# Index scores in 64 rows: the products with the keys' low half of two heads, issued in turn into different PSUM banks

## The chip, the cores and the metric

One core of one Trainium2 chip runs the whole program. The metric is the time of one execution in microseconds, on the device; several executions are made and their median is taken. A profiled execution has its own time, and its span runs from the first to the last instruction.

## The reference

Two residual layers on 512 tokens of width 1024: a sparse attention whose keys are chosen by an indexer, and a dilated attention. The change touches only the indexer's scores in the first layer:

```python
iq = rotary(iq.reshape(B_, S, A_IDX_HEADS, A_IDX_DIM), pos)      # 16 heads of 64
ik = rotary(ik.reshape(B_, S, 1, A_IDX_DIM), pos)[:, :, 0]       # one key of 64 for all heads
iw = iw * (A_IDX_HEADS ** -0.5 * A_IDX_DIM ** -0.5)
rel = jax.nn.relu(jnp.einsum('bqhd,bsd->bqsh', iqb, ik))
score = jnp.einsum('bqsh,bqh->bqs', rel, iwb).astype(jnp.float32)
score = jnp.where(causal, score, -jnp.inf)
_, sel = lax.top_k(score, top_k)                                 # 128 of up to 512 keys
```

Blocks of 128 queries are taken one after another. The first block has only 128 keys before it, all of which are chosen, so the kernel makes scores for query blocks 1, 2 and 3 only, against 256, 384 and 512 keys.

## The kernel before

Every float32 operand of TensorE is split into a high part, rounded to the matmul's type, and a low part, the rest. A product of two such operands is normally three matmuls: high by high, high by low, low by high.

**Index queries.** The 16 index heads come as eight tiles of two heads (`IDX_TILES`, t = 0 to 7). TensorE projects a tile for the three query blocks (`project(G_IQ[t], tokens=CHOOSING)`, 24 matmuls of 384 columns). VectorE rotates it (`index_rope`, lines 1419, 1428 and 1436). ScalarE and GpSimd then build two operands of 128 rows (`index_hi` and `index_lo`). `first_head` has the first head's high part in rows 0 to 63 and its low part in rows 64 to 127. `second_head` has the second head's low part in rows 0 to 63 and its high part in rows 64 to 127. `ik[:, 0, :]` holds the keys' high part in both halves of its rows, and `ik[:, 1, :]` the keys' low part in both halves.

**Scores of a tile.** `index_scores(t)` makes for each head and each query block i = 3, 2, 1 two matmuls into one PSUM bank: line 548 with `ik[:, 0, :]`, which gives high by high and low by high at once in its 128 rows, and line 549 with `ik[:, 1, :]`, which gives high by low and, besides, low by low. Both use the same 128 by 128 stationary operand. The first head's three blocks come first (banks 2 to 4), then the second head's (banks 5 to 7). ScalarE applies ReLU in place (`relu`, line 981), and VectorE multiplies by the head's weight and adds to `score` in SBUF (`add_scores`, line 1453). Both go through the six blocks in the same order as TensorE.

**Order on the engines.** Each engine has its own program, written out by hand, and semaphores between them. On TensorE the projection of tile t is followed by `index_scores(t - 2)`; the last two score steps stand behind the projections of the attention's key and of a gate. On VectorE `index_rope(t)` is followed by `add_scores(t - 2)`. A bank of `index_scores(t)` may be overwritten once `add_scores(t - 1)` has read it, which `score_ready` tells. `index_hi(t)` on ScalarE waits until `index_scores(t - 2)` is done, since the operands have two buffers (`t % 2`).

**The only other matmuls of fewer than 128 rows** are the three transposes in `turn_iw` (line 528): the 16 index weights of three token blocks, in 16 rows and 16 columns. Their input is a VectorE copy from line 1638, and the identity comes by one DMA. The transposes of the attention's value in `turn_v` (line 555) have 128 rows.

Of the kernel before, what the change touches and what calls it, by code (L numbers as in the profile page):

```python
# [9 lines left out]
ALU = mybir.AluOpType  # L10
ACT = mybir.ActivationFunctionType

P = 128
D_MODEL, SEQ, D_INNER = 1024, 512, 2048
KT = D_MODEL // P
QB = SEQ // P
HEADS, HEAD_DIM = 16, 128
IDX_HEADS, IDX_DIM = 16, 64
# [11 lines left out]
OFF = [P * i * (i + 1) // 2 for i in range(QB)]  # L30
# [126 lines left out]
S_BANK, T_BANK = 2, 5  # L157
# [7 lines left out]
FILL, FILL_BEHIND, FILL_GATE = ((0, 2), (0, 3), (0, 4)), ((1, 2), (1, 3)), ((1, 4),)  # L165
WARM, WARM_BANK = 10, 7
IQ_STEPS = range(3, IDX_TILES)

# [23 lines left out]
def build(nc, xT, x_rows, last_gains, weights, rope_tables, dilated_bias, causal_bias, ident_in, out):  # L194
    with ExitStack() as ctx:
        def sb(name, shape, dt=F32):
            return ctx.enter_context(nc.sbuf_tensor(name, shape, dt))

        def sem(name):
            return ctx.enter_context(nc.semaphore(name))  # L200

        ps = ctx.enter_context(nc.psum_tensor("ps", [P, 8, SEQ], F32))
# [26 lines left out]
        first_head, second_head = q_hi, q_lo  # L229
# [28 lines left out]
        ik = sb("ik", [P, 2, SEQ], F32R)  # L258
        score = sb("score", [P, COLS - P])
# [44 lines left out]
        iw = sb("iw", [P, QB - 1, IDX_HEADS])  # L304
# [37 lines left out]
        rotated_ready, sin_ready, cos_ready = sem("rotated_ready"), sem("sin_ready"), sem("cos_ready")  # L342
        rope_hi_ready, rope_lo_ready = sem("rope_hi_ready"), sem("rope_lo_ready")
        iwT_ready, iw_turned, iw_ready = sem("iwT_ready"), sem("iw_turned"), sem("iw_ready")
        idx_done, rel_ready, score_ready = sem("idx_done"), sem("rel_ready"), sem("score_ready")
        score_zeroed, left_ready, top8_ready, top8_taken = (
            sem("score_zeroed"), sem("left_ready"), sem("top8_ready"), sem("top8_taken"))
        bias_ready = sem("bias_ready")
# [18 lines left out]
        def rotated_at(r):  # L367

            if r <= R_IQ or r in (R_K, R_B):
                return rotated_ready, {R_K: R_IQ + 2, R_B: R_IQ + 3}.get(r, r + 1)  # L370
            head, part = divmod(r - R_B, 2)
            n = n_of(G_IQ[r - R_IQ] if r < R_K else G_Q[r - R_Q] if r < R_B else G_OF[("qk"[part], head)])
            return bank_read[BANK[n]], TURN[n] + 1
# [81 lines left out]
        def _(pe):  # L455
# [25 lines left out]
            def project(g, part=range(KT), tokens=ALL, u_after=None):  # L481
                n = n_of(g)
                if 0 in part:
                    if TURN[n]:
                        pe.wait_ge(bank_read[BANK[n]], TURN[n])
                    wait_for_tile(pe, g)
                for at in part:
                    if u_after is not None:
                        pe.wait_ge(u_lo_ready, u_after + at + 1)
                    step(g, at, tokens)  # L490
# [41 lines left out]
            def index_scores(t):  # L532

                pe.wait_ge(rope_lo_ready, t + R_IQ + 1)
                if t == 0:

                    pe.wait_ge(ik_lo_ready, 1)
                    pe.wait_ge(rstd_ready, 1)
                    pe.wait_ge(iw_ready, 1)
                    pe.wait_ge(bank_read[3], 1)  # L540
                    pe.wait_ge(bank_read[4], 1)
                for s, head in enumerate((first_head, second_head)):
                    for kk, i in enumerate((3, 2, 1)):
                        if t:
                            pe.wait_ge(score_ready, 6 * (t - 1) + 3 * s + kk + 1)
                        out = ps[:, (S_BANK, T_BANK)[s] + i - 1, 0:(i + 1) * P]
                        qs, ks = slice(i * P, (i + 1) * P), slice(0, (i + 1) * P)
                        pe.matmul(out, head[:, t % 2, qs], ik[:, 0, ks], start=True, stop=False)
                        pe.matmul(out, head[:, t % 2, qs], ik[:, 1, ks], start=False, stop=True).then_inc(idx_done, 1)

            def turn_v(g):
                n = n_of(g)
# [295 lines left out]
            project(G_Z[0], range(6, KT))  # L848
            project(G_V)
            index_scores(0)  # L850
            for t in IQ_STEPS:
                project(G_IQ[t], tokens=CHOOSING)
                index_scores(t - 2)
            project(G_K)
            index_scores(IDX_TILES - 2)
            project(G_Z[1])
            index_scores(IDX_TILES - 1)
# [25 lines left out]
        def _(act):  # L883
            def split_w(g):
                act.wait_ge(w_landed[g % 2], landed(g))
                if g >= G_B:
                    act.wait_ge(tile_done, done_at(HELD_BY[g]))
                elif g >= SLOTS:
                    act.wait_ge(tile_done, g - SLOTS + 1)
                act.activation(his[slot_of(g)], w_raw[:, g % 2, :], ACT.Copy).then_inc(w_hi_ready, 1)  # L890
# [75 lines left out]
            def index_hi(t):  # L966
                r, half = R_IQ + t, P // 2
                act.wait_ge(*rotated_at(r))
                if t >= 2:
                    act.wait_ge(idx_done, 6 * (t - 1))  # L970
                act.activation(first_head[0:half, t % 2, CHOOSING], rotated[0:half, r % 2, CHOOSING], ACT.Copy)
                act.activation(second_head[half:P, t % 2, CHOOSING], rotated[half:P, r % 2, CHOOSING],
                               ACT.Copy).then_inc(rope_hi_ready, 1)

            def relu(t):

                for s in range(2):
                    for kk, i in enumerate((3, 2, 1)):
                        act.wait_ge(idx_done, 6 * t + 3 * s + kk + 1)
                        bank = ps[:, (S_BANK, T_BANK)[s] + i - 1, 0:(i + 1) * P]  # L980
                        act.activation(bank, bank, ACT.Relu).then_inc(rel_ready, 1)

            def v_part():
                act.wait_ge(v_turned, 1)
# [179 lines left out]
            act.activation(ik[0:P // 2, 0, :], rotated[0:P // 2, 0, :], ACT.Copy)  # L1164
            act.activation(ik[P // 2:P, 0, :], rotated[0:P // 2, 0, :], ACT.Copy).then_inc(rope_hi_ready, 1)
            index_hi(0)
            act.wait_ge(rope_lo_ready, R_IQ)
            act.activation(ik[P // 2:P, 1, :], ik[0:P // 2, 1, :].bitcast(F32), ACT.Copy).then_inc(ik_lo_ready, 1)
            split_w(6)
            split_w(G_Z[0] + AHEAD)  # L1170
            index_hi(1)
            silu(0, 0, G_Z[0])
            relu(0)
            index_hi(2)
            split_w(G_V + AHEAD)
            for t in IQ_STEPS:
                relu(t - 2)
                index_hi(t)
                split_w(G_IQ[t] + AHEAD)
            split_w(G_K + AHEAD)  # L1180
            relu(IDX_TILES - 2)
            rope_hi(R_K, k_hi)
            split_w(G_Z[1] + AHEAD)
# [30 lines left out]
        def _(dve):  # L1214
# [224 lines left out]
            def index_rope(t):  # L1439
                dve.wait_ge(tile_done, G_IQ[t] + 1)  # L1440
                dve.wait_ge(*rotated_at(R_IQ + t - 1))
                index_sines(t, range(4))
                index_cosine(t)
                index_sum(t)

            def add_scores(t):
                for s in range(2):
                    for kk, i in enumerate((3, 2, 1)):
                        dve.wait_ge(rel_ready, 6 * t + 3 * s + kk + 1)
                        if 6 * t + 3 * s + kk > 2:  # L1450
                            dve.wait_ge(score_ready, 6 * t + 3 * s + kk - 2)
                        cols, head = slice(OFF[i] - P, OFF[i] + i * P), 2 * t + s
                        dve.scalar_tensor_tensor(out=score[:, cols],
                                                 in0=ps[:, (S_BANK, T_BANK)[s] + i - 1, 0:(i + 1) * P],
                                                 scalar=iw[:, i - 1, head:head + 1], in1=score[:, cols],
                                                 op0=ALU.mult, op1=ALU.add).then_inc(score_ready, 1)

            def take_eight(r):
                for i in range(1, QB):
# [211 lines left out]
            dve.wait_ge(iw_ready, 1)  # L1671
            dve.wait_ge(score_zeroed, 2)
            add_scores(0)
            for t in IQ_STEPS:
                index_rope(t)
                add_scores(t - 2)
# [10 lines left out]
            for z in range(3, EARLY_GATES - 1):  # L1687
# [5 lines left out]
                if z in (5, 7, 9, 11):  # L1693
# [12 lines left out]
                                     op1=ALU.subtract).then_inc(bias_ready, 1)  # L1706
# [26 lines left out]
        def _(pool):  # L1733
            def split_w(g, moved=0):

                if moved:
                    pool.wait_ge(rope_lo_ready, moved)
                pool.wait_ge(w_hi_ready, hi_count(g))
                pool.tensor_tensor(los[slot_of(g)], w_raw[:, g % 2, :], his[slot_of(g)].bitcast(F32),  # L1739
                                   ALU.subtract).then_inc(w_lo_ready, 1)  # L1740
# [138 lines left out]
            split_w(G_V + AHEAD, moved=R_IQ + 3)  # L1879
            for t in IQ_STEPS:  # L1880
                tile = G_IQ[t] + AHEAD
# [93 lines left out]
```

## Time and profile before

| | us |
|---|---|
| median of 3 runs | 916.07 |
| lowest and highest run | 915.92, 918.1 |
| the profiled execution | 915.98 |
| its span, first to last instruction | 914.2 |
| TensorE matmul busy in the span | 907.7 (99%) |
| VectorE busy | 647.9 (71%) |
| ScalarE busy | 435.0 (48%) |
| GpSimd busy | 557.0 (61%) |

1.78 us of the profiled execution lie outside its span. The core's mean granted TensorE clock was 0.998. PE is TensorE's matmul, PEld its weight load, DVE VectorE, ACT ScalarE, POOL GpSimd. Matmuls are pipelined and their ends are modelled: the time that one takes in a dense run is read from start to start, not from the duration shown.

### The profile page before, as it was taken

How to read it: one execution, taken by the hardware profiler on the slowest of the kernel's cores; microseconds unless marked ns; L12 is line 12 of the kernel's file. 1: busy time of each engine (PE TensorE's matmuls, PEld its weight loads, DVE VectorE, ACT ScalarE, POOL GpSimd, SP SyncE). 2: the span in 40 equal slices, each digit the busy share in tenths (PEclk: the TensorE clock that was granted, in tenths of full speed). 3: DMA queues.
4: the chain of work that ended last, by engine and by line, in shares of the span. 5: the costliest groups of instructions: out<-in, count | busy, mean ns of one | idle time of the engine just before them, and what ended most of it. 6: DMA issues, size and time to landing. Idle time of an engine off the chain costs nothing.

```text
span 914.2 us, 12537 instructions
## 1 busy us (share of the span) xinstructions
PE 907.7 (99%) x4355; PEld 772.0 (84%) x4355; DVE 647.9 (71%) x1450; ACT 435.0 (48%) x793; POOL 557.0 (61%) x418
## 2 busy tenths in 40 slices
PE   9999999999999999999999999999999999999997
PEld 8898888888888888888888888888888888888886
DVE  7898898677767751137887788889888787785213
ACT  6765323455545643254435545543444544554334
POOL 2766544555555554457767767677577668664545
PEclk9999999999999999999999999999999999999999
DMA  9422332111211123222222212222222222221322
GB/s 336 142 92 70 118 110 96 47 47 47 70 47 47 47 86 122 92 92 93 92 93 92 73 66 93 93 75 87 71 92 93 93 68 72 91 93 50 134 70 93
DMA packets 24255, 81.95 MB, mean 90 GB/s; under 512 B 2688, under 2 KB 3200, under 8 KB 24192
## 3 DMA queue, kind: packets, MB, share of 16 engines
q1 hardware_dynamic: 23616, 80.10, 26.3%
q10 hardware_dynamic: 576, 1.05, 0.3%
q8 instruction: 35, 0.57, 0.3%
q14 instruction: 28, 0.23, 0.1%
HBM read 79.04 MB, written 2.10 MB: 89 GB/s over the span
## 4 chain that ended last, share of the span: by engine, by line
PE 99%; DMA 1%; ACT 0%; DVE 0%; ACTq 0%; POOLq 0%; issue 0%; DVEq 0%
PE ps L475 18%; PE ps L476 17%; PE ps L477 17%; PE ps L647 3%; PE ps L646 3%; PE ps L506 3%; PE ps L505 3%; PE ps L645 3%; PE ps L507 3%; PE ps L656 3%; PE ps L657 3%; PE ps L658 3%; PE ps L571 2%; PE ps L584 2%; PE ps L572 2%; PE ps L573 2%
## 5 line engine op out<-in xcount | busy, mean ns | idle before, releaser
L1739 POOL TENSOR_TENSOR w_lo<-w_raw,w_hi 128x1024 fp32r<-128x1024 f32 x120 | 290.8, 2427 | 202.4 <-ACT w_hi L890 201.5
L475 PE MATMUL ps<-u_hi,w_hi 128*128 128x512 f32 (+1 forms) x648 | 250.7, 387 | 0.1
L476 PE MATMUL ps<-u_lo,w_hi 128*128 128x512 f32 (+1 forms) x648 | 249.5, 385 | 0.0
L477 PE MATMUL ps<-u_hi,w_lo 128*128 128x512 f32 (+1 forms) x648 | 249.3, 385 | 0.0
L890 ACT ACTIVATE w_hi<-w_raw 128x1024 fp32r<-128x1024 f32 x120 | 126.2, 1055 | 65.3 <-PE ps L477 29.3
L475 PEld LDWEIGHTS ps<-u_hi,w_hi 128*128 128x128 f32 x648 | 121.7, 188 | 23.4 <-issue 0.5
L477 PEld LDWEIGHTS ps<-u_hi,w_lo 128*128 128x128 f32 x648 | 121.7, 188 | 23.4
L476 PEld LDWEIGHTS ps<-u_lo,w_hi 128*128 128x128 f32 x648 | 121.7, 188 | 22.4
L1502 DVE STREAM_TRANSPOSE bias_a<-neg_s 32x320 f32<-32x320 f32 x240 | 120.7, 503 | 12.6 <-POOL neg_s L1800 9.1
L1017 ACT ACTIVATE probs<-neg_s,neg_max 128x128 f32<-128x128 f32 (+3 forms) x128 | 70.5, 552 | 33.8 <-DVE neg_max L1484 33.8
L1810 POOL TENSOR_TENSOR pT_both<-bias_a,pT_both 128x896 fp32r<-128x896 f32 (+1 forms) x30 | 46.6, 1574 | 49.6 <-ACT pT_both L1037 49.6
L1391 DVE TENSOR_TENSOR by_sin<-ps,scaled 64x512 f32<-64x512 f32 x94 | 64.7, 689 | 4.8 <-PE ps L477 0.7
L1037 ACT ACTIVATE pT_both<-bias_a 128x896 fp32r<-128x896 f32 (+1 forms) x30 | 20.5, 730 | 99.3 <-DVE bias_a L1502 99.3
L1800 POOL TENSOR_SCALAR neg_s<-probs,inv_den 128x256 f32<-128x256 f32 x90 | 38.9, 454 | 40.4 <-DVE inv_den L1491 40.4
L1509 DVE TENSOR_TENSOR pT_both<-ps,pT_both 128x384 fp32r<-128x384 f32 (+1 forms) x51 | 27.5, 595 | 43.4 <-ACT pT_both L1023 43.4
L1790 POOL TENSOR_SCALAR probs<-probs,inv_den 128x512 f32<-128x512 f32 (+1 forms) x68 | 36.3, 552 | 23.1 <-DVE inv_den L1491 23.1
L1548 DVE TENSOR_TENSOR o_lo<-gated,o_hi 128x512 fp32r<-128x512 f32 x16 | 19.9, 1258 | 36.9 <-ACT o_hi L1051 36.9
L1023 ACT ACTIVATE pT_both<-ps 128x384 fp32r<-128x384 f32 (+1 forms) x51 | 23.2, 528 | 40.3 <-PE ps L584 40.3
L1005 ACT ACTIVATE gated<-z_f 128x512 f32<-128x512 f32 x32 | 20.0, 625 | 39.1 <-DVE z_f L1352 39.1
L1352 DVE TENSOR_TENSOR z_f<-ps,rstd 128x512 f32<-128x512 f32 x32 | 21.9, 685 | 19.6 <-ACT gated L1005 12.3
L1238 DVE STREAM_TRANSPOSE h<-h 32x128 f32<-32x128 f32 x112 | 33.9, 303 | 1.7
L1400 DVE TENSOR_TENSOR rotated<-ps,by_sin 128x512 f32<-128x512 f32 x47 | 32.5, 692 | 1.6
(326 smaller groups left out, 1991.2 us busy)
## 6 DMA issues: line engine op xcount, KB each, us to landing
w_raw<-weights SPq DMA_DIRECT2D x136, 512.0 KB, 3.3
gated<-x_rows SPq DMA_DIRECT2D x4, 512.0 KB, 8.2
h<-x_turned SPq DMA_DIRECT2D x6, 256.0 KB, 5.8
out<-gated SPq DMA_DIRECT2D x6, 256.0 KB, 2.0
table<-rope_tables SPq DMA_DIRECT2D x2, 512.0 KB, 7.7
h<-x_turned ACTq DMA_DIRECT2D x2, 256.0 KB, 3.5
w_raw<-weights SPq DMA_DIRECT2D x2, 256.0 KB, 5.4
neg_s<-weights SPq DMA_DIRECT2D x1, 512.0 KB, 7.1
```

The costliest lines, as they stand in the source:

```text
L475: pe.matmul(out, high, u_hi[:, k, tokens], start=(at == 0), stop=False)
L476: pe.matmul(out, high, u_lo[:, k, tokens], start=False, stop=False)
L477: last = pe.matmul(out, low, u_hi[:, k, tokens], start=False, stop=(at == KT - 1))
L890: act.activation(his[slot_of(g)], w_raw[:, g % 2, :], ACT.Copy).then_inc(w_hi_ready, 1)
L1017: act.activation(probs[:, cols], neg_s[:, cols], ACT.Exp, bias=neg_max[:, i:i + 1], scale=-1.0, accum_out=den[:, i:i + 1]).then_inc(exp_do ...
L1238: last = dve.transpose(target[cols_at:cols_at + 32, :, rows_at:rows_at + 32], source[rows_at:rows_at + 32, :, cols_at:cols_at + 32])
L1391: dve.tensor_tensor(by_sin[out, :], ps[other, BANK[n], :], scaled[other, 1, :], ALU.mult).then_inc(sin_ready, 1)
L1502: last = dve.transpose(target[cols_at:cols_at + 32, :, rows_at:rows_at + 32], source[rows_at:rows_at + 32, :, cols_at:cols_at + 32])
L1739: pool.tensor_tensor(los[slot_of(g)], w_raw[:, g % 2, :], his[slot_of(g)].bitcast(F32), ALU.subtract).then_inc(w_lo_ready, 1)
L1790: pool.tensor_scalar(probs[:, cols], probs[:, cols], inv_den[:, i:i + 1], 1.0, ALU.mult, ALU.mult).then_inc(probs_ready, 1)
L1800: last = pool.tensor_scalar(blocks[:, place:place + (count - 1) * step + 1:step, :], probs[:, cols].rearrange("p (b c) -> p b c", c=P), in ...
L1810: pool.tensor_tensor(pT_lo[:, part], turned[:, part], pT_hi[:, part].bitcast(F32), ALU.subtract).then_inc(turned_lo_ready, 1)
```

## The change

The product with the keys' low half is made in 64 rows: the first head's in rows 0 to 63, the second head's in rows 64 to 127, which are the rows that hold their high parts. Low by low is no longer computed. For each query block the two heads' matmuls of 128 rows come first, then the two of 64 rows directly in turn, into two different banks. So blocks of the two heads alternate on TensorE. ScalarE and VectorE take the six blocks in a new order, `IDX_ORDER`, and the semaphore of finished blocks becomes one for each head.

```diff
+IDX_ORDER = ((0, 3), (0, 2), (1, 3), (0, 1), (1, 2), (1, 1))
+IDX_PLACE = {part: at for at, part in enumerate(IDX_ORDER)}
+IDX_ROWS = (slice(0, IDX_DIM), slice(IDX_DIM, P))
...
-                for s, head in enumerate((first_head, second_head)):
-                    for kk, i in enumerate((3, 2, 1)):
+                heads = first_head, second_head
+                for i in (3, 2, 1):
+                    qs, ks = slice(i * P, (i + 1) * P), slice(0, (i + 1) * P)
+                    outs = [ps[:, bank + i - 1, ks] for bank in (S_BANK, T_BANK)]
+                    for s in range(2):
                         if t:
-                            pe.wait_ge(score_ready, 6 * (t - 1) + 3 * s + kk + 1)
-                        out = ps[:, (S_BANK, T_BANK)[s] + i - 1, 0:(i + 1) * P]
-                        qs, ks = slice(i * P, (i + 1) * P), slice(0, (i + 1) * P)
-                        pe.matmul(out, head[:, t % 2, qs], ik[:, 0, ks], start=True, stop=False)
-                        pe.matmul(out, head[:, t % 2, qs], ik[:, 1, ks], start=False, stop=True).then_inc(idx_done, 1)
+                            pe.wait_ge(score_ready, 6 * (t - 1) + IDX_PLACE[s, i] + 1)
+                        pe.matmul(outs[s], heads[s][:, t % 2, qs], ik[:, 0, ks], start=True, stop=False)
+
+                    for s in range(2):
+                        half = IDX_ROWS[s]
+                        pe.matmul(outs[s], heads[s][half, t % 2, qs], ik[half, 1, ks], start=False,
+                                  stop=True).then_inc(idx_done[s], 1)
...
                 if t >= 2:
-                    act.wait_ge(idx_done, 6 * (t - 1))
+                    act.wait_ge(first_idx_done, 3 * (t - 1))
+                    act.wait_ge(second_idx_done, 3 * (t - 1))
...
-                for s in range(2):
-                    for kk, i in enumerate((3, 2, 1)):
-                        act.wait_ge(idx_done, 6 * t + 3 * s + kk + 1)
-                        bank = ps[:, (S_BANK, T_BANK)[s] + i - 1, 0:(i + 1) * P]
-                        act.activation(bank, bank, ACT.Relu).then_inc(rel_ready, 1)
+                for s, i in IDX_ORDER:
+                    act.wait_ge(idx_done[s], 3 * t + QB - i)
+                    bank = ps[:, (S_BANK, T_BANK)[s] + i - 1, 0:(i + 1) * P]
+                    act.activation(bank, bank, ACT.Relu).then_inc(rel_ready, 1)
...
+                for s, i in IDX_ORDER:
+                    dve.wait_ge(rel_ready, 6 * t + IDX_PLACE[s, i] + 1)
+                    if s:
+                        dve.wait_ge(score_ready, 6 * t + IDX_PLACE[0, i] + 1)
+                    elif t:
+                        dve.wait_ge(score_ready, 6 * (t - 1) + IDX_PLACE[1, i] + 1)
```

The body of `add_scores` below these waits is the same instruction as before.

## Rows read from the trace of the kernel before

**Rows 1.** The page: TensorE's busy time, and the chain that ended last.
```profile
PE 907.7 (99%) x4355; PEld 772.0 (84%) x4355; DVE 647.9 (71%) x1450; ACT 435.0 (48%) x793; POOL 557.0 (61%) x418
...
PE 99%; DMA 1%; ACT 0%; DVE 0%; ACTq 0%; POOLq 0%; issue 0%; DVEq 0%
```

**Rows 2.** Line 549's instructions: durations, first and last start, forms.
```profile
L549 PE MATMUL ps<-ik,q_hi x24: 282/338/397, 37.0 to 84.4; 128*128 128x512 f32 x8, 128*128 128x384 f32 x8, 128*128 128x256 f32 x8
...
L549 PE MATMUL ps<-ik,q_lo x24: 278/337/397, 38.0 to 85.4; 128*128 128x512 f32 x8, 128*128 128x384 f32 x8, 128*128 128x256 f32 x8
```

**Rows 3.** Timeline of TensorE, index scores of tile 0 (start us, us).
```profile
36.52 0.39 PE L477 MATMUL ps<-u_hi,w_lo 128*128 128x512 f32 x1
36.74 0.39 PE L548 MATMUL ps<-ik,q_hi 128*128 128x512 f32 x1
...
37.78 0.40 PE L548 MATMUL ps<-ik,q_lo 128*128 128x512 f32 x1
...
38.26 0.34 PE L548 MATMUL ps<-ik,q_lo 128*128 128x384 f32 x1
...
38.60 0.28 PE L548 MATMUL ps<-ik,q_lo 128*128 128x256 f32 x1
...
38.84 0.34 PE L475 MATMUL ps<-u_hi,w_hi 128*128 128x384 f32 x1
```

**Rows 4.** Timeline around the 16-row transposes: matmuls, then weight loads.
```profile
20.54 0.34 PE L477 MATMUL ps<-u_hi,w_lo 128*128 128x384 f32 x1
20.81 0.35 PE L528 MATMUL ps<-ident,probs 16*128 16x16 f32 x3
21.10 0.45 PE L475 MATMUL ps<-u_hi,w_hi 128*128 128x384 f32 x1
21.38 0.34 PE L476 MATMUL ps<-u_lo,w_hi 128*128 128x384 f32 x1
...
20.81 0.26 PEld L528 LDWEIGHTS ps<-ident,probs 16*128 16x128 f32 x3 [0.25 <-issue]
21.10 0.19 PEld L475 LDWEIGHTS ps<-u_hi,w_hi 128*128 128x128 f32 x1
21.20 0.19 PEld L476 LDWEIGHTS ps<-u_lo,w_hi 128*128 128x128 f32 x1
```

**Rows 5.** Timeline around the 128-row transposes: matmuls, then weight loads.
```profile
96.24 0.39 PE L477 MATMUL ps<-u_hi,w_lo 128*128 128x512 f32 x1
96.47 0.60 PE L555 MATMUL ps<-ident,probs 128*128 128x128 f32 x4
...
96.24 0.58 PEld L555 LDWEIGHTS ps<-ident,probs 128*128 128x128 f32 x4
```

**Rows 6.** What line 528 waits for: the copy, the DMA's issue.
```profile
16.57 0.69 DVE L1638 COPY probs<-ps 16x512 f32<-16x512 f32 x1 [1.69 <-PE ps L817]
...
ident<-identity SPq DMA_DIRECT2D x1, 64.0 KB, 6.4
```

**Rows 7.** Timeline of VectorE in the stretch of the index scores.
```profile
43.20 2.27 DVE L1419 TENSOR_TENSOR by_sin<-ps,table 32x384 f32<-32x384 f32 x4 [1.48 <-PE ps L477]
...
49.85 2.27 DVE L1419 TENSOR_TENSOR by_sin<-ps,table 32x384 f32<-32x384 f32 x4
...
56.50 2.28 DVE L1419 TENSOR_TENSOR by_sin<-ps,table 32x384 f32<-32x384 f32 x4
...
66.53 3.23 DVE L1453 SCALAR_TENSOR_TENSOR score<-ps,iw,score 128x512 f32<-128x512 f32 x6
...
79.98 3.24 DVE L1453 SCALAR_TENSOR_TENSOR score<-ps,iw,score 128x512 f32<-128x512 f32 x6
```

**Rows 8.** Timeline of TensorE: tiles 4 and 5 begin.
```profile
61.96 0.39 PE L548 MATMUL ps<-ik,q_hi 128*128 128x512 f32 x1
...
68.28 0.39 PE L548 MATMUL ps<-ik,q_hi 128*128 128x512 f32 x1
```

**Rows 9.** The stretch of all index scores: busy us by engine, clock, DMA.
```profile
36.74:85.54 48.80, 48.80 (x266) 45.42 (x264) 46.30 (x81) 31.22 (x63) 35.58 (x23) 1.00 0.30 98
```

More of the change, by code:

```diff
@@ L344, in build @@
         iwT_ready, iw_turned, iw_ready = sem("iwT_ready"), sem("iw_turned"), sem("iw_ready")
-        idx_done, rel_ready, score_ready = sem("idx_done"), sem("rel_ready"), sem("score_ready")
+        first_idx_done, second_idx_done = sem("first_idx_done"), sem("second_idx_done")
+        idx_done = (first_idx_done, second_idx_done)
+        rel_ready, score_ready = sem("rel_ready"), sem("score_ready")
         score_zeroed, left_ready, top8_ready, top8_taken = (
@@ L1446, in add_scores @@
             def add_scores(t):
[L1447 to L1456, printed above, removed]
+                for s, i in IDX_ORDER:
[4 more added lines that the diff above has]
+                        dve.wait_ge(score_ready, 6 * (t - 1) + IDX_PLACE[1, i] + 1)
+                    cols, head = slice(OFF[i] - P, OFF[i] + i * P), 2 * t + s
+                    dve.scalar_tensor_tensor(out=score[:, cols],
+                                             in0=ps[:, (S_BANK, T_BANK)[s] + i - 1, 0:(i + 1) * P],
+                                             scalar=iw[:, i - 1, head:head + 1], in1=score[:, cols],
+                                             op0=ALU.mult, op1=ALU.add).then_inc(score_ready, 1)
             def take_eight(r):
```

## Prediction, made before the changed kernel was run

> **What bounds the kernel now.** I read the page first: TensorE is busy for 907.7 of 914.2 us, and the chain that ended last is TensorE for 99% [rows 1]. So time taken out of TensorE's stream comes out of the end, one for one, unless another engine is found to be nearly as late in the same stretch. Then I read line 549 by its forms, since the change bears on its 48 matmuls: eight tiles, two heads, widths of 512, 384 and 256 [rows 2]. Then the timeline of one tile, for the time from start to start, which is what a matmul costs in a dense run: a pair (line 548, line 549) takes 38.26 - 37.78 = 0.48 us at 512 columns, 0.34 at 384 and 0.24 at 256, half of each being line 549's: 0.24, 0.17 and 0.12. A whole tile takes 38.84 - 36.74 = 2.10 us [rows 3]. Then I looked for what the trace shows of matmuls of fewer than 128 rows next to such of 128, and found one place, the three transposes of 16 rows [rows 4], and for contrast the four transposes of 128 rows [rows 5]. Last I read VectorE in the stretch of the scores [rows 7], because every score bank must be read by it before the next tile may write it; the stretch runs at a granted clock of 1.00, and VectorE is busy for 46.30 of its 48.80 us [rows 9].
>
> **What the change removes.** If the two matmuls of 64 rows run side by side, a pair costs what one costs now. Line 549 takes half of a tile, 1.05 us for both heads; one half of that, 0.525 us per tile, goes away. Eight tiles: 8 x 0.525 = 4.2 us of TensorE. No row here shows two matmuls side by side; from below the gain is nothing (one after the other, as every pair in rows 3), from above 4.2 us. I take side by side, since the two use different rows of operands and different banks, so that I see nothing that they share.
>
> **What it adds: changes between 128 and fewer rows.** The order for each query block becomes 128, 128, 64, 64 rows, so there are three changes into 64 rows and three out of it per tile, 24 of each in all. The one place of the trace where the number of rows changes is dear [rows 4]. In: the last 128-row matmul of 384 columns starts at 20.54 and gives way after 0.17, at 20.71; the first weight load of 16 rows starts only at 20.81, where a 128-row load starts together with the matmul ahead of it. Weight load and matmul then follow each other closely: three loads lie in 0.26 us, of which the last is 0.14 long, so they start about 0.06 apart, and I put the first matmul's stream 0.02 behind its load, at 20.83. That is 0.12 us lost on the way in. Out: the third transpose has a duration of about 0.21 within a group that ends at 21.16, so it starts at about 20.95; the next 128-row load starts at 21.10, the load after it at 21.20, and the matmul after it at 21.38. Taking 0.17 back from 21.38, the first 128-row stream starts at 21.21. That is 0.25 us lost on the way out, after a transpose of 16 columns which itself takes next to nothing.
>
> Three other explanations I can exclude. The inputs were there: the copy of the index weights ended at 17.26, and the identity's DMA, issued at about 12, landed 6.4 us later [rows 6]; the profile too names no releaser, only "issue". It isn't that they are transposes: those of 128 rows have their first load at 96.24, together with the matmul ahead, and the first of them starts 0.23 us behind it, as in any dense run [rows 5]. Nor is it a wait as such, since tile 0 of the scores stands behind six waits, and starts 36.74 - 36.52 = 0.22 us behind the matmul ahead of it, without a gap [rows 3]. What remains is the number of rows (or the 16 columns, which I think less likely, as the way in is late already before any of the 16 columns has run).
>
> So I price one trip into 64 rows and back at 0.12 + 0.25 = 0.37 us, plus 0.06 for the second matmul's weight load, which stands between the two streams: 0.43 us beside the stream itself. From below the price is nothing, from above 0.12 + 0.25 + 3 x 0.06 = 0.55 (the whole excursion of rows 4). I take 0.43, for these are the nearest rows, with a fast end of 0.37 if the second load is hidden.
>
> The Trainium skill, page "TensorEngine Tiling (Array Packing)", section "Tiling Modes" (Key Properties), states that a change of the tiling mode, as against a change of tile, drains TensorE; with 128 and 64 rows as two modes, that speaks for a price at each of the 48 changes, and it gives none. The trace agrees as far as 16 rows go, with 0.12 and 0.25 us in rows 4; no run here shows 64.
>
> **The sum.** Per tile: three trips of 0.43 are 1.29, less 0.525 that pairing saves: 0.765 us more. Eight tiles: +6.1 us. With 0.37 it is 8 x (1.11 - 0.525) = +4.7, with 0.55 8 x (1.65 - 0.525) = +9.0. Nothing covers it: TensorE is the chain. The profiled execution took 915.98 us (span 914.2 and 1.78 outside), so 915.98 + 6.1 = 922.1; the median of the runs shown, 916.07, is 0.09 higher, which changes nothing.
>
> **Edits that I cost at nothing.** ScalarE and VectorE have the same 48 instructions each, in another order. Two semaphores in place of one, and one more wait in `index_hi`, are met at the same moment as before, when the tile's scores are done. TensorE's waits: the second head's first block now needs the third of the six additions of the tile before, early in the step. VectorE's cycle is 56.50 - 49.85 = 6.65 us [rows 7], TensorE's is 68.28 - 61.96 = 6.32 [rows 8]; with the trips it is 6.32 + 0.77 = 7.09, so VectorE, which falls behind now, would keep up, and the waits are met. Without the trips this cover is gone, and that is the next point.
>
> **Rival one, side by side and no price for the change of rows.** TensorE alone would win 4.2 us. But VectorE has no idle time from 43.20 to the end of the additions of tile 6 at 79.98 + 3.24 = 83.22, and each of its cycles is already 0.33 longer than TensorE's. Its start at 43.20 was released by a projection [rows 7] that stands behind one score step, so it moves up by only 0.53. The additions of tile 4 would end at 66.53 + 3.23 - 0.53 = 69.23; tile 5's last block on TensorE needs the last of them, and two streams of 0.12 are still to come: 69.47, where tile 5 ends now at 68.28 + 2.10 = 70.38. From there to the end of tile 7, whose last matmul starts at 85.4 [rows 2] and so gives way at 85.54, the end of the stretch in rows 9, it is 15.16 us, then 2 x 0.525 less, 14.11: 83.58. The gain is 85.54 - 83.58 = 1.96 us, not 4.2: 914.0 us. That is under 0.3%, 2.75 us here, about what a measurement of this kernel can tell from no change. To be faster by more than that, VectorE's cycle would have to shrink too, for which I see no reason. For this rival: 64 rows are not 16, and the price rests on a single event. The Trainium skill, page "TensorE: Matmul & The Clock Gate", Part 3, states that matmuls in distinct row groups overlap, the second starting about 4 ns behind the first, and names no price for the change; by it alone the pair costs one stream, as in this rival.
>
> **Rival two, a price on one side only.** If the way in is hidden, or the load on the way out, the trip costs about 0.2 us: 24 x 0.2 - 4.2 = +0.6, so 916.6. The point from which the sign turns is 4.2 / 24 = 0.175 us a trip; slower by over 0.3% begins at (4.2 + 2.75) / 24 = 0.29.
>
> **Rival three, the pair isn't side by side.** Then nothing is saved. With the trips it is 24 x 0.43 = +10.3 us, 926.3; without them 916.0. Against it stand the different rows and banks.
>
> **How the numbers follow.** My forecast (trips as in rows 4, pair side by side) has 0.50, rival one 0.22, rival two 0.12, rival three with trips 0.10 and without 0.06. The forecast is 922.1, its own range 920.7 to 925.0. Slower by over 0.3%: 0.50 + 0.10 and a little of rival two, 0.62. Within 0.3%: most of rivals one and two, and three without trips, 0.31. Faster by over 0.3%: 0.07, a share of rival one in which VectorE's cycle doesn't hold as tightly as I count. The range must hold 8 in 10, so it reaches down to rival one and up past the forecast, and leaves out the slow form of rival three and the upper end of the price: 913.8 to 924.2.
>
> **What the profile after would show.** Right: per query block, a 64-row weight load that starts some 0.1 us after the stream ahead has ended, not with it; two 64-row matmuls whose starts lie about 0.06 apart; a 128-row load behind them that comes late again; a tile of about 2.9 us instead of 2.10; VectorE idle for some tenths in each cycle. Wrong by rival one: loads of 64 rows that start together with the matmul ahead, a tile of about 1.6 us, and TensorE waiting for VectorE's additions in tiles 3 to 5. Wrong by rival three: starts of the two 64-row matmuls a whole stream apart, 0.24, 0.17 and 0.12.

## The result, and the profile after

The changed kernel takes 920.99 us (median; 920.89 to 921.13) against 915.92 of the kernel before beside it: ratio 1.0052, interval 1.0039 to 1.0065. It is 5.07 us slower; 6.1 had been forecast. The profiled execution's span grew from 914.2 to 919.1 us.

The page of the kernel after: TensorE's busy time, and the chain that ended last.

```profile
PE 912.7 (99%) x4355; PEld 767.8 (84%) x4355; DVE 648.4 (71%) x1450; ACT 435.2 (47%) x793; POOL 556.2 (61%) x418
...
PE 99%; DMA 1%; ACT 0%; DVE 0%; ACTq 0%; POOLq 0%; issue 0%; DVEq 0%
```

TensorE has as many matmuls as before and is still the whole chain [rows 1]; its busy time grew by 5.0 us, with no wait for another engine behind it. The timeline of tile 0 after, matmuls first, then weight loads:

```profile
36.51 0.39 PE L556 MATMUL ps<-ik,q_hi 128*128 128x512 f32 x1
36.74 0.39 PE L556 MATMUL ps<-ik,q_lo 128*128 128x512 f32 x1
37.05 0.50 PE L560 MATMUL ps<-ik,q_hi 64*128 64x512 f32 x1
37.06 0.50 PE L560 MATMUL ps<-ik,q_lo 64*128 64x512 f32 x1
37.49 0.45 PE L556 MATMUL ps<-ik,q_hi 128*128 128x384 f32 x1
37.77 0.34 PE L556 MATMUL ps<-ik,q_lo 128*128 128x384 f32 x1
...
38.85 0.38 PE L560 MATMUL ps<-ik,q_lo 64*128 64x256 f32 x1
39.16 0.44 PE L482 MATMUL ps<-u_hi,w_hi 128*128 128x384 f32 x1
39.44 0.34 PE L483 MATMUL ps<-u_lo,w_hi 128*128 128x384 f32 x1
```

```profile
36.51 0.19 PEld L556 LDWEIGHTS ps<-ik,q_lo 128*128 128x128 f32 x1
37.05 0.18 PEld L560 LDWEIGHTS ps<-ik,q_hi 64*128 64x128 f32 x1 [0.35 <-issue]
37.06 0.18 PEld L560 LDWEIGHTS ps<-ik,q_lo 64*128 64x128 f32 x1
37.48 0.19 PEld L556 LDWEIGHTS ps<-ik,q_hi 128*128 128x128 f32 x1 [0.24 <-issue]
37.59 0.19 PEld L556 LDWEIGHTS ps<-ik,q_lo 128*128 128x128 f32 x1
```

Read them against [rows 3]. The pair is there: two 64-row matmuls 0.01 us apart, and their loads 0.01 apart too. So is the price of a trip, as the prediction calls the change into 64 rows and back. The second 128-row matmul starts at 36.74 and gives way 0.23 later, at 36.97; the 64-row loads start only at 37.05, where a 128-row load starts with the matmul ahead (36.51 and 36.51). On the way out the 128-row load starts at 37.48, and the one after it, which tells that the stream is running, at 37.59. As the next matmul starts at 37.77, and 0.17 is what 384 columns take, the first 128-row stream starts at 37.60. From 36.97 to 37.60 are 0.63 us, for a stream of 0.23: a trip costs 0.40 beside its stream. The tile, from 36.51 to 39.44 - 0.17 = 39.27, takes 2.76 us in place of 2.10.

All middle tiles show the same on VectorE, which now waits for TensorE once in each cycle:

```profile
50.58 2.28 DVE L1431 TENSOR_TENSOR by_sin<-ps,table 32x384 f32<-32x384 f32 x4 [0.33 <-PE ps L484]
...
57.53 2.28 DVE L1431 TENSOR_TENSOR by_sin<-ps,table 32x384 f32<-32x384 f32 x4 [0.33 <-PE ps L484]
```

The cycle is 57.53 - 50.58 = 6.95 us, set by TensorE, against 6.32 of TensorE before [rows 8] and 6.65 of VectorE [rows 7]. That is 0.63 more per tile, and 8 x 0.63 = 5.04 us, nearly all of the 5.07 measured. If the pairs save the 0.525 that the prediction gave them, three trips cost 1.155, one trip 0.385 us.

### The profile page after: what moved, and what is told of

It is laid out like the page before. It is cut to its first block, busy times and chain, and to the rows that moved or that the text cites. A ratio compares the mean times of both kernels' runs of the same rounds, so it can differ in the third digit from the quotient of the medians.

```text
span 919.1 us, 12537 instructions
## 1 busy us (share of the span) xinstructions
PE 912.7 (99%) x4355; PEld 767.8 (84%) x4355; DVE 648.4 (71%) x1450; ACT 435.2 (47%) x793; POOL 556.2 (61%) x418
## 4 chain that ended last, share of the span: by engine, by line
PE 99%; DMA 1%; ACT 0%; DVE 0%; ACTq 0%; POOLq 0%; issue 0%; DVEq 0%
PE ps L482 18%; PE ps L483 17%; PE ps L484 17%; PE ps L657 3%; PE ps L658 3%; PE ps L514 3%; PE ps L512 3%; PE ps L513 3%; PE ps L659 3%; PE ps L670 3%; PE ps L669 3%; PE ps L668 3%; PE ps L583 2%; PE ps L596 2%; PE ps L584 2%; PE ps L585 2%
```

## The experiments

The theory: each trip from 128 to 64 rows and back costs some 0.385 us, each pair side by side saves a stream, and VectorE limits any gain. The rivals: the new order and its waits; no real overlap; a price for each 64-row matmul; any change in the number of rows. The first two are tried each in a run of its own, the third by the number of trips, the fourth by 96 rows.

**The order alone.** 128 rows in the second products again:

```diff
-                        half = IDX_ROWS[s]
-                        pe.matmul(outs[s], heads[s][half, t % 2, qs], ik[half, 1, ks], start=False,
+                        pe.matmul(outs[s], heads[s][:, t % 2, qs], ik[:, 1, ks], start=False,
```

> The changed kernel with its new order of blocks, its new semaphores and waits, but with 128 rows in the second products again (so low by low is computed again): no change of rows, nothing side by side. Theory (the time goes to the changes between 128 and 64 rows): back at the time of the kernel before, 915.9, within 0.5 us. Rival (the new order of the banks and waits costs the time): 921 as the changed kernel, or at least 918.

Measured: 915.93 us against 915.87 (0.9996, 0.9987 to 1.0005). The order, the two semaphores and the waits cost nothing.

**Both second products in the same rows.**

```diff
-                        half = IDX_ROWS[s]
+                        half = IDX_ROWS[0]
```

> The changed kernel, but both heads' second products in rows 0 to 63, so that they share rows and can't run side by side. For the second head this makes low by low in place of high by low, with the same sizes. Theory: side by side saves one stream of each pair, 0.525 us per tile, so this is 8 x 0.525 = 4.2 us slower than the changed kernel, 925.2. Rival (the pairs do not really run side by side, the trace only shows near starts): no difference, 921.

Measured: 924.82 us (1.0095, 1.0080 to 1.0110), 3.8 more than the changed kernel, where 4.2 was expected. The timeline of its tile 0:

```profile
37.24 0.49 PE L560 MATMUL ps<-ik,q_hi 64*128 64x512 f32 x1
37.57 0.39 PE L560 MATMUL ps<-ik,q_lo 64*128 64x512 f32 x1
37.90 0.44 PE L556 MATMUL ps<-ik,q_hi 128*128 128x384 f32 x1
```

The second now starts 0.33 behind the first, not 0.01. So the overlap is real time, and the gain of the change was made; the trips cost more than it. Nothing is saved in this run, so it prices the trips without any assumption on the pairs: it is 924.82 - 915.87 = 8.95 us slower than the kernel before, 0.37 for each of its 24 trips. The 3.8 us that the pairs save, 0.48 per tile, are a little under the 0.525 assumed above, which is why that gave 0.385.

**Two trips per tile, and one.** The 128-row products of a group of blocks, then its 64-row products; for one trip the group is `((3, 2, 1),)`:

```diff
-                for i in (3, 2, 1):
...
+                for blocks in ((3,), (2, 1)):
+                    for i in blocks:
...
+                            pe.matmul(ps[:, bank + i - 1, ks], heads[s][:, t % 2, qs], ik[:, 0, ks], start=True, stop=False)
+                    for i in blocks:
...
+                            pe.matmul(ps[:, bank + i - 1, ks], heads[s][half, t % 2, qs], ik[half, 1, ks], start=False,
+                                      stop=True).then_inc(idx_done[s], 1)
```

> The changed kernel with two trips into 64 rows per tile in place of three: the first query block alone, then the other two with their four 128-row products first and their four 64-row products behind. Theory (a price per trip, 0.385 us as the changed kernel's trace shows it): 8 x 0.385 = 3.1 us faster than the changed kernel, 917.9. Rival (a price per matmul of 64 rows, whose number is the same): 921.

> One trip per tile: all six 128-row products of a tile, then all six of 64 rows. Theory by TensorE alone: 16 x 0.385 = 6.2 us faster than the changed kernel, 914.8. By the theory with VectorE's cycle of 6.65 us as a second bound, TensorE has to wait for VectorE's additions in the middle tiles, and the time stays at about 915.7. Rival (a price per matmul of 64 rows): 921.

Measured: 917.76 us (1.0019, 1.0009 to 1.0028) with two, 915.97 (1.0000, 0.9990 to 1.0009) with one. From three trips to two it is 920.99 - 917.76 = 3.2 us for eight trips, 0.40 each, with the same matmuls, so the price is not one per matmul. From two to one it is only 1.8, and TensorE's own sum, 914.8, isn't reached. The timeline of tile 4 with one trip tells why:

```profile
62.63 0.33 PE L556 MATMUL ps<-ik,q_hi 128*128 128x384 f32 x1
63.11 0.45 PE L556 MATMUL ps<-ik,q_lo 128*128 128x384 f32 x1 [0.15 <-DVE score L1467]
63.40 0.28 PE L556 MATMUL ps<-ik,q_hi 128*128 128x256 f32 x1
```

The second head's matmul starts 0.48 behind the first head's, not 0.17: it waits for VectorE's addition of the tile before, which frees its bank.

**Each 64-row product alone, 48 trips.** The kernel before, with

```diff
-                        pe.matmul(out, head[:, t % 2, qs], ik[:, 1, ks], start=False, stop=True).then_inc(idx_done, 1)
+                        half = slice(s * IDX_DIM, (s + 1) * IDX_DIM)
+                        pe.matmul(out, head[half, t % 2, qs], ik[half, 1, ks], start=False, stop=True).then_inc(idx_done, 1)
```

> The kernel before in its old order, each second product alone in the 64 rows of its head (low by low is left out, as in the changed kernel): 48 trips into 64 rows, none of them a pair, so nothing is saved. Theory: 48 x 0.385 = 18.5 us slower than before, 934.4. Rival (64 rows are dear only where two run at once, or because of the order): about 916.

Measured: 944.47 us (941.88 to 945.75; 1.0306, 1.0290 to 1.0322): 28.6 slower, not 18.5. In tile 0 the price of a trip is as expected: from the first 128-row matmul to the projection behind the tile,

```profile
36.48 0.39 PE L548 MATMUL ps<-ik,q_hi 128*128 128x512 f32 x1
...
40.80 0.45 PE L475 MATMUL ps<-u_hi,w_hi 128*128 128x384 f32 x1
```

and 0.11 more until that stream runs, as in the others: 4.43 us in place of 2.10, 2.33 for six trips, 0.39 each. Most of the rest is the clock. Two stretches of this kernel, of 20 and of 10 us: busy us of the engines, then the granted clock, the DMA share and GB/s:

```profile
20.00:40.00 20.00, 20.00 (x91) 15.87 (x89) 17.43 (x38) 15.07 (x25) 10.96 (x11) 1.00 0.48 179
...
50.00:60.00 10.00, 10.00 (x33) 8.21 (x33) 4.84 (x10) 3.96 (x8) 4.38 (x3) 0.73 0.15 53
```

From 40 to 100 us the six means are 0.93, 0.73, 0.96, 0.84, 0.84 and 0.85: TensorE, which is shown busy throughout, spent part of the time at the lower of its two levels (1.2 in place of 2.4 GHz). The shortfalls from 1.00 sum to 0.85, and 0.85 x 10 = 8.5 us is my estimate of what that lost. With 48 x 0.39 = 18.7 it gives 27.2. The profiled execution, from which these rows come, took 941.88 us, 26.05 more than the 915.83 of the kernel before beside it, so the sum is about 1 us too high. The changed kernel, with half as many trips, kept a granted clock of 1.00 over its scores.

**96 rows in the second products.**

```diff
-                        half = IDX_ROWS[s]
+                        half = slice(0, 96)
```

> The changed kernel with rows 0 to 95 in both second products, which so take wrong parts of the operands; the numbers of instructions and columns are the same. Theory in its narrow form (only the step to an array cut in two halves of 64 rows is dear, and 96 rows still take the whole array): as the order alone, 915.9. Theory in its wide form (any change in the number of rows is dear): 24 trips of 0.385 and nothing saved, 915.9 + 9.2 = 925.1.

Measured: 915.90 us (1.0000, 0.9991 to 1.0009): free. The loads of its tile 0:

```profile
36.69 0.19 PEld L560 LDWEIGHTS ps<-ik,q_hi 96*128 96x128 f32 x1
36.92 0.19 PEld L560 LDWEIGHTS ps<-ik,q_lo 96*128 96x128 f32 x1
```

Each starts with the matmul ahead of it (36.69 and 36.91). So a smaller number of rows is not by itself what costs; the step to 64 rows is, and it was so with 16 [rows 4]. The wide form of the theory falls. No count of rows between 64 and 96 was tried.

**No second products at all.**

```diff
-                        pe.matmul(out, head[:, t % 2, qs], ik[:, 0, ks], start=True, stop=False)
-                        pe.matmul(out, head[:, t % 2, qs], ik[:, 1, ks], start=False, stop=True).then_inc(idx_done, 1)
+                        pe.matmul(out, head[:, t % 2, qs], ik[:, 0, ks], start=True, stop=True).then_inc(idx_done, 1)
```

> The kernel before without the second products (high by low and low by low are left out): no trips, and 1.05 us of TensorE less per tile. If TensorE alone sets the end, 8 x 1.05 = 8.4 us faster, 907.5. If VectorE's cycle of 6.65 us is the second bound that the prediction saw, the gain ends where tile 7's last block waits for the additions of tile 6, which move up by one tile's saving only: about 3.2 us faster, 912.7.

Measured: 916.51 us (915.34 to 917.48; 1.0004, 0.9995 to 1.0013): no gain, where I had expected 3.2. TensorE was given 8.4 us, and none of it came out at the end. The granted clock seems to have a part in the median: the five executions with a mean of 0.999 or 1.000 took 915.34 to 916.11, the five with 0.996 to 0.998 took 916.90 to 917.48. But none came near 912.7. TensorE's waits in this stage (engine, line, what it waited for, us in total, times, longest), and VectorE behind the additions of tile 5:

```profile
PE ps L475 <- DVE by_cos L1376: 1.7, 1, 1.7
PE ps L548 <- DVE score L1452: 0.8, 3, 0.3
...
PE ps L475 <- POOL w_lo L1738: 0.4, 1, 0.4
```

```profile
76.46 3.61 DVE L1339 TENSOR_TENSOR scaled<-table,rstd 128x512 f32<-128x512 f32 x2
80.11 3.24 DVE L1452 SCALAR_TENSOR_TENSOR score<-ps,iw,score 128x512 f32<-128x512 f32 x6
83.38 1.39 DVE L1375 TENSOR_TENSOR by_sin<-ps,scaled 64x512 f32<-64x512 f32 x2
84.78 0.69 DVE L1376 TENSOR_TENSOR by_cos<-ps,scaled 128x512 f32<-128x512 f32 x1
```

Besides the additions, and a short wait for weights from GpSimd behind tile 0, there is a wait that I hadn't seen. The gate's projection behind tile 7 writes the bank that holds the attention's key, and `key_rope` must have read it. That read ends at 84.78 + 0.69 = 85.47, and the projection starts at 85.53. In the kernel before this projection starts at 85.54, the end of the stretch in [rows 9], and the key's bank had been read there at 84.66 + 0.69 = 85.35:

```profile
84.66 0.69 DVE L1377 TENSOR_TENSOR by_cos<-ps,scaled 128x512 f32<-128x512 f32 x1
...
85.54 0.40 PE L475 MATMUL ps<-u_hi,w_hi 128*128 128x512 f32 x1
```

The two engines arrived there 0.2 us apart, and a quicker TensorE mostly waits.

**Each head in its own rows.** All three products of a block in 64 rows (`high` is `IDX_ROWS[s]`), one trip per tile:

```diff
+                        pe.matmul(outs[s], first_head[high, t % 2, qs], ik[high, 0, ks], start=True, stop=False)
                     for s in range(2):
...
+                        pe.matmul(outs[s], second_head[high, t % 2, qs], ik[high, 0, ks], start=False, stop=False)
+                    for s in range(2):
...
+                        pe.matmul(outs[s], first_head[high, t % 2, qs], ik[high, 1, ks], start=False,
                                   stop=True).then_inc(idx_done[s], 1)
...
-                act.activation(first_head[0:half, t % 2, CHOOSING], rotated[0:half, r % 2, CHOOSING], ACT.Copy)
-                act.activation(second_head[half:P, t % 2, CHOOSING], rotated[half:P, r % 2, CHOOSING],
+                act.activation(first_head[:, t % 2, CHOOSING], rotated[:, r % 2, CHOOSING],
...
+                pool.tensor_tensor(second_head[:, t % 2, CHOOSING], rotated[:, r % 2, CHOOSING],
+                                   first_head[:, t % 2, CHOOSING].bitcast(F32), ALU.subtract).then_inc(rope_lo_ready, 1)
```

> Another layout: the first head's high and low parts both in rows 0 to 63, the second head's in rows 64 to 127, in two operands; all three products of a block (high by high, low by high, high by low) run in 64 rows, the two heads side by side, so a tile has one trip. ScalarE and GpSimd build each operand with one instruction in place of two. Low by low is left out. TensorE: per block three streams in place of four, 0.525 us per tile less, and 0.385 for the trip: 0.14 less per tile, 1.1 in all, 914.8. With VectorE's cycle as the second bound about 0.7 us faster than before, 915.2. If the pairs of one layout had a price of their own, or the changed operands came late, 916 to 917.

Measured: 916.59 us (1.0009, 1.0000 to 1.0018), not the gain expected. TensorE waits for the key's bank here too:

```profile
76.10 4.48 DVE L1354 TENSOR_TENSOR scaled<-table,rstd 128x512 f32<-128x512 f32 x2
...
86.04 0.50 PE L482 MATMUL ps<-u_hi,w_hi 128*128 128x512 f32 x1 [0.83 <-DVE by_cos L1391]
```

VectorE's scaling of the tables took 4.48 us in this run, against 3.61 in the run above, while GpSimd was at work on weights.

**The table scaling moved** to where GpSimd waits for ScalarE, ahead of the additions of tile 5: in the kernel before, without the second products, and with each head in its own rows.

```diff
                 index_rope(t)
+                if t == IDX_TILES - 1:
+                    dve.wait_ge(table_landed, 16)
+                    scale_tables(rstd[:, :])
                 add_scores(t - 2)
-            dve.wait_ge(table_landed, 16)
-            scale_tables(rstd[:, :])
```

> The kernel before, with VectorE's scaling of the rotary tables moved from behind the additions of tile 5 to ahead of them, where GpSimd waits and so leaves SBUF to it. Control for the next two. TensorE sets the end in the kernel before, so freeing the key's bank earlier buys nothing by itself: 915.9, within 0.5 us.

> As the run without the second products (high by low and low by low left out), with the table scaling moved. Theory, from that run's trace: the gate's projection behind tile 7 waits until VectorE's key rotation has read the bank it writes, and the scaling of the tables (3.6 us) stands ahead of that; with it moved the wait goes and what remains is VectorE's additions: 1.7 to 2.8 us faster than before, 913.1 to 914.2. If additions alone set the limit and the bank's wait doesn't matter: 916 again.

> As the layout with each head in its own rows (low by low left out, one trip per tile), with the table scaling moved. TensorE's own sum is 1.1 us less than before; VectorE's additions in the middle tiles take some of it back. Theory: 914.9 to 915.5. If the second bound were something else: 916.6 again, as without the move.

Measured: 915.82 us (1.0002, 0.9993 to 1.0011) for the move alone; 914.56 (0.9983, 0.9974 to 0.9992) without the second products; 915.99 (1.0001, 0.9992 to 1.0010) with each head in its own rows. The kernel before stood at 915.78 beside them. VectorE without the second products:

```profile
72.46 1.28 DVE L1339 TENSOR_TENSOR scaled<-table,rstd 128x512 f32<-128x512 f32 x2
73.66 6.39 DVE L1452 SCALAR_TENSOR_TENSOR score<-ps,iw,score 128x512 f32<-128x512 f32 x12
80.08 1.39 DVE L1375 TENSOR_TENSOR by_sin<-ps,scaled 64x512 f32<-64x512 f32 x2
81.48 0.69 DVE L1376 TENSOR_TENSOR by_cos<-ps,scaled 128x512 f32<-128x512 f32 x1
```

The scaling takes 1.28 us there, the key's bank is free 3.3 us earlier (0.9 of it because this execution began its scores at 36.42 and the one above at 37.32), and the wait for it is gone; 1.2 us of 8.4 come through. What is left in the list of TensorE's waits from this stage is 1.1 us for VectorE's additions, in four waits, and 0.4 for GpSimd's weights behind tile 0. Tiles 4 and 5 tell more than that list, since a modelled end hides a short wait:

```profile
60.19 0.39 PE L548 MATMUL ps<-ik,q_hi 128*128 128x512 f32 x1
...
66.86 0.40 PE L548 MATMUL ps<-ik,q_hi 128*128 128x512 f32 x1
```

They start 6.67 us apart, which is VectorE's cycle of 6.65 [rows 7] and not TensorE's 6.32 [rows 8].

In the layout of own rows the bank's wait is gone as well, and the list shows no wait from this stage at all. The timeline shows what became of the 1.1 us. Here are the last matmul of the projection ahead of tile 0 and the second matmul of the projection behind it, then the same two for tile 4:

```profile
36.26 0.39 PE L484 MATMUL ps<-u_hi,w_lo 128*128 128x512 f32 x1
...
38.64 0.33 PE L483 MATMUL ps<-u_lo,w_hi 128*128 128x384 f32 x1
...
60.95 0.34 PE L484 MATMUL ps<-u_hi,w_lo 128*128 128x384 f32 x1
...
63.80 0.34 PE L483 MATMUL ps<-u_lo,w_hi 128*128 128x384 f32 x1
```

The scores of tile 0 run from 36.26 + 0.23 = 36.49 (0.23 is what 512 columns take) to 38.64 - 0.17 = 38.47: 1.98 us, 0.12 less than the 2.10 of the kernel before. Tile 4, whose blocks need the additions of tile 3, takes 2.51, from 60.95 + 0.17 to 63.80 - 0.17; tile 5 takes 2.49 and tile 6 2.38. That is 1.4 us more in three tiles than 1.98 each, and takes back more than the 8 x 0.12 = 1.0 us that the layout saves. No version here beats the kernel before but the one that leaves out work.

## Why the prediction was right

**The sign and the mechanism** held. A trip into 64 rows was priced from the 16-row transposes [rows 4], and after the change the weight loads on either side of a step start late in the same manner, into 64 rows (37.05) and out (37.48). The prediction's reason, "the number of rows", was too wide: 96 rows next to 128 cost nothing. The Trainium skill, page "TensorEngine Tiling (Array Packing)", section "Tiling Modes", says that a change of mode drains TensorE and a change of tile doesn't. The traces agree: late loads on the way into 64 rows and out, none at 96 rows, and none between two 64-row matmuls in different rows. That a drain is what the load waits for is the word of that page of the Trainium skill. The rows show only that the load starts after the stream ahead has ended.

**Side by side** held: the timeline shows the second matmul 0.01 us behind the first, and the run in the same rows 0.33. The Trainium skill, page "TensorE: Matmul & The Clock Gate", Part 3, has the second start about 4 ns behind the first. The trace agrees, as far as its 0.01 us tell.

**The size** was 6.1 us against 5.07. The term that was too large is the 0.06 us of each trip for the second matmul's weight load: the two loads start 0.01 apart. Without it the trip was priced at 0.37, and measured 0.37 to 0.40: 0.37 by the run in the same rows, 0.385 over the tiles, 0.40 from three trips to two. The pairs saved 3.8 us in place of 4.2, and 24 x 0.37 - 3.8 = 5.1. That a price taken from one event with 16 rows fits 64 so closely was in part luck. The fast end of the forecast, +4.7, was nearer than its middle.

**Edits costed at nothing** were so: the order alone gave 915.93. VectorE keeps up and idles 0.33 us a cycle, as said.

**Rival one** had the wrong price, though it did not come true. I gave a free change of rows 1.96 us of gain, by following VectorE's additions. The run without the second products, which gives TensorE more than that, gained nothing: the key's bank is free 0.2 us before TensorE needs it in the kernel before, a slack that I hadn't looked up. Moving VectorE up by the 0.53 us that rival one gives it, this slack leaves about 0.7 us of gain, an estimate from these rows. A trip at no price would have brought less than I wrote.

**Open:** why the granted clock fell with 48 trips and not with 24; I tried no number between, and the run with 24 trips and nothing side by side kept 1.00 as well. What a step into or out of 64 rows waits for is open too. Whether the table scaling is slow because GpSimd holds SBUF is argued from its durations, 1.28 us beside an idle GpSimd, 3.61 and 4.48 beside a busy one, not tried apart.

## What to carry to other kernels

Count the changes between whole-array and half-array matmuls before counting what pairs save: here a pair has to save over 0.37 to 0.40 us to pay for its trip, and the widest, 512 columns, saves 0.24. So collect 64-row work behind one trip, and ask then which engine frees the banks. When TensorE is 99% busy, a second engine may still be within 0.2 us of it in one stage: look up the slack of each wait there, the bank of the next stage's projection too, before crediting a saving in full.

## What the runs showed of the hardware that I had not expected

- 96 rows next to 128 cost nothing (915.90 us against 915.83), while 64 rows cost 0.37 to 0.40 us a trip.
- Two 64-row matmuls in different rows start within 0.01 us, weight loads included; in the same rows 0.33 us apart at 512 columns, on the way in.
- With 48 lone trips TensorE's granted clock fell to means of 0.73 to 0.96 over 60 us, worth some 8.5 us by estimate.
- One VectorE operation on two SBUF operands, 128 by 512, took 0.64 us beside an idle GpSimd, 1.81 on average beside a busy one (1.28 and 3.61 for two).
